# Swapping two VectorE steps in the gating loop of an RWKV-7 output stage, and dropping one TensorE wait

**Trace summary.** The page is one execution under the profiler, slowest core; times in us unless marked ns, Lnnn a source line. Parts: engine busy times, 40 slices in busy tenths (PEclk is TensorE's granted clock), DMA queues, the critical chain, the costliest instruction groups (busy, mean ns, idle before and its releaser), DMA issues. The chain is left out here.

```text
span 2239.3 us, 50033 instructions
## 1 busy us (share of the span) xinstructions
PE 2022.2 (90%) x21448; PEld 1812.9 (81%) x21448; DVE 923.0 (41%) x1521; ACT 642.5 (29%) x1057; POOL 128.1 (6%) x167
## 2 busy tenths in 40 slices
PE   4789889998989999995799989999999899999995
PEld 3656556776989999995699759998864899999995
DVE  5323542223253333335943264544525353333334
ACT  2112334443142212221533333332212132212222
POOL 0001000431000000000000020000223000000000
PEclk7888899999999999997899989999979999999998
DMA  4012400874122232321132000001012223232321
GB/s 124 20 51 77 131 0 4 248 240 154 57 76 84 85 95 76 98 60 36 48 90 80 29 1 3 3 3 41 3 50 72 58 80 89 75 95 84 89 71 40
DMA packets 229236, 158.00 MB, mean 71 GB/s; under 512 B 12504, under 2 KB 221247, under 8 KB 228928
## 3 DMA queue, kind: packets, MB, share of 16 engines
q1 hardware_dynamic: 223412, 136.93, 20.5%
q0 software_dynamic: 5376, 18.36, 2.7%
q10 hardware_dynamic: 268, 0.08, 0.0%
HBM read 149.96 MB, written 5.34 MB: 69 GB/s over the span
## 5 line engine op out<-in xcount | busy, mean ns | idle before, releaser
L311 PE MATMUL ps<-ffn_xh,ffn_wh 128*128 128x280 f32 x1408 | 297.9, 293 | 18.0 <-DVE ffn_xl L1358 13.7
L311 PE MATMUL ps<-ffn_xh,ffn_wl 128*128 128x280 f32 x1408 | 299.2, 294 | 0.0
L311 PE MATMUL ps<-ffn_xl,ffn_wh 128*128 128x280 f32 x1408 | 296.4, 292 | 0.0
L311 PEld LDWEIGHTS ps<-ffn_xh,ffn_wh 128*128 128x128 f32 x1408 | 226.2, 190 | 19.0 <-issue 18.8
L311 PEld LDWEIGHTS ps<-ffn_xh,ffn_wl 128*128 128x128 f32 x1408 | 226.5, 190 | 0.0
L311 PEld LDWEIGHTS ps<-ffn_xl,ffn_wh 128*128 128x128 f32 x1408 | 224.0, 190 | 0.0
L1260 ACT CAST ffn_wh<-wa 128x1024 fp32r<-128x1024 f32 x88 | 91.3, 1041 | 210.0 <-PE ps L311 182.4
L311 PE MATMUL ps<-ffn_hid_h,ffn_wl 128*128 128x280 f32 x704 | 148.3, 292 | 0.0
L311 PE MATMUL ps<-ffn_hid_l,ffn_wh 128*128 128x280 f32 x704 | 147.6, 291 | 0.0
L311 PE MATMUL ps<-ffn_hid_h,ffn_wh 128*128 128x280 f32 x704 | 147.6, 291 | 0.0
L317 DVE TENSOR_TENSOR ffn_wl<-wa,ffn_wh 128x1024 fp32r<-128x1024 f32 x88 | 107.6, 1225 | 88.6 <-ACT ffn_wh L1260 88.6
(11 more groups left out here) (360 smaller groups left out, 3707.8 us busy)
## 6 DMA issues: line engine op xcount, KB each, us to landing
wa<-in_ffn_w_gate SPq DMA_DIRECT2D x44, 512.0 KB, 3.6
wa<-in_ffn_w_up SPq DMA_DIRECT2D x44, 512.0 KB, 3.6
arena<-in_cache SPq DMA_DIRECT2D x77, 160.0 KB, 3.5
wb<-in_ffn_w_down SPq DMA_DIRECT2D x16, 768.0 KB, 4.8
wb<-in_ffn_w_down SPq DMA_DIRECT2D x16, 640.0 KB, 4.4
arena<-in_cache POOLq DMA_DIRECT2D x63, 160.0 KB, 3.5
wb<-in_cache SPq DMA_DIRECT2D x40, 160.0 KB, 3.4
wb<-in_cache POOLq DMA_DIRECT2D x28, 160.0 KB, 3.6
```

What stands on the lines that cost most here:

```text
L311: mm = nc.tensor.matmul(dst[:, s, 0:HALF], a[:, c * width:(c + 1) * width], b[:, c, s * HALF:(s + 1) * HALF], start=first and n == 0, stop ...
```

**Old kernel.**

| what | value |
|---|---|
| time, median of 3 runs | 2243.22 us (2240.99 to 2244.51) |
| the profiled execution's own time | 2240.99 us |
| span of the profiled execution | 2239.3 us |
| TensorE (PE) busy | 2022.2 us, 90% |
| VectorE (DVE) busy | 923.0 us, 41% |
| ScalarE (ACT) busy | 642.5 us, 29% |
| GpSimd (POOL) busy | 128.1 us, 6% |
| mean granted clock of TensorE | 0.949 |

**Task.**

```python
mu = jnp.mean(y, axis=-1, keepdims=True)
var = jnp.mean(jnp.square(y - mu), axis=-1, keepdims=True)
y = ((y - mu) * lax.rsqrt(var + LNX_EPS)).reshape(B, T, D) * lnx_w.astype(f32) + lnx_b.astype(f32)
bonus = jnp.sum(r * k * r_k.astype(f32), axis=-1, keepdims=True) * v
y = y + bonus.reshape(B, T, D)
out = (y * g.astype(f32)).astype(h.dtype) @ w_o
```

**Change tried.** In VectorE's loop, scaling chunk m now comes ahead of gating chunk m-1; it came behind it before. TensorE no longer waits for all 8 chunks to be scaled before the product with `w_o`.

```diff
@@ -2292,7 +2292,6 @@
                     spread_out(m)
                     if m >= 1 and m + 1 < DC:
                         gate(m + 1)
-                pe.wait_ge(scaled, DC)
                 for n in range(DC):
                     cut.multiply(pe, n, 0, DC, gated_h, gated_l, (gated_low, 0) if n == 0 else None)
 
@@ -2358,12 +2357,12 @@
                 for n in range(2):
                     cut.cut_low(dve, n, DC * P)
                 for m in range(DC + 2):
-                    if 1 <= m < DC + 1:
-                        gate(m - 1)
                     if m < DC:
                         dve.wait_ge(var_spread, m + 1)
                         nc.vector.scalar_tensor_tensor(out=split(yv[:, m]), in0=split(yv[:, m]), scalar=vcol("lnx_w", m),
                                                        in1=halves(SPREAD_AT[m % 2]), op0=ALU.mult, op1=ALU.mult).then_inc(scaled, 1)
+                    if 1 <= m < DC + 1:
+                        gate(m - 1)
                     if m >= 2:
                         low(m - 2)
                 for n in range(DC):
```

**After the run.** Run time went up by 0.95%.

The changed kernel takes 2264.86 us (median; 2263.52 to 2267.39), the kernel before 2243.86 us in the same series. The ratio is 1.0095, with a 95% interval of 1.008 to 1.011: 21 us slower, and 3 us above the top of the predicted range.

The account below looks back on a forecast made before the run. The prediction took TensorE to bound the gating loop. Its terms, +8.8 us for the ring and -1.15 us for the earlier product, summed to +7.7 us; with 2 us for the clock it forecast 2252.8 us, range 2248.5 to 2262 us.

Parts of the forecast that it names:

- TensorE bounds the loop before: In the gating loop before the change, TensorE runs gates and spreads almost back to back, 3.73 us a chunk.
- The ring, five laps of 5.5 us, +8.8 us: In the gating loop, the swap makes TensorE and VectorE wait in a circle: 5.5 us per chunk, not 3.73, five times.
- The earlier product, -1.15 us: At the loop's end, the dropped wait lets the product with w_o start once the last spread is issued: -1.15 us.
- The low parts come just in time: At the start of the product with w_o, the low parts of the last chunks arrive just about in time.
- The clock, 2 us: In the loop, TensorE's 1.9 us idle gaps may drop the clock once or several times, 1 to 2 us each; 2 us taken.
- No slack behind the stage: After the loop, the product keeps TensorE busy, so nothing downstream absorbs the shift.
- The strongest way to end not slower: In the loop, waits overlap with TensorE's queued work and only the product's earlier start remains: 2242 us; faster 0.02, same 0.05.

**Why the prediction was wrong: the ring was right, its clock was not.**

The main cause of the measured 21 us: VectorE's scaling of chunk m now stands ahead of its gate of chunk m-1. This closes a ring of waits: TensorE's gate waits for VectorE's gate, which stands behind the scaling, the scaling waits for TensorE's spread, and TensorE issues that spread only behind its gate. A lap, from one scaling to the next, then runs step by step, and the idle gap that it leaves TensorE each time keeps the clock at 1.2 GHz for the whole loop. In the profiled executions the stage, from the first spread to the last addition of the product, grew by 25.8 us, from 79.5 to 105.3. With the same waits and the gap filled by three idle products it grew by 7.2 us, with the clock back at 1.00 within the first lap. So in these executions the ring costs 7.2 us net of the earlier start of the product with `w_o`, and the low clock the other 18.6 us. By the medians the same split is 7.0 us (2250.54 against 2243.58) and about 14 (2264.86 against 2250.54): the profiled execution of the changed kernel was 7.9 us above its median.

Point by point:

- **TensorE bounds the loop before.** Right. It took 3.73 us a chunk and was busy 18.6 of 19.5 us there.
- **The ring, five laps of 5.5 us, +8.8 us.** Right. At full clock, with the three idle products in the gap, the lap was 5.48 us, five of them 27.4 us against 18.9 before, +8.5 us. With the spread put ahead of the gate on TensorE, and the rest of the change left in, the laps were 3.61 us and the kernel 2239.24 us beside 2242.73 before: no loss. VectorE's swap alone, with TensorE's wait for all scalings kept, gave the same laps of 8.75 us and 2275.31 us in its one execution, so the dropped wait has no part in the loss. The idle gap was 1.60 us and not 1.9.
- **The earlier product, -1.15 us.** Right in size at full clock: in the old order with a wait for only seven scalings the stage was 1.2 us shorter. In the changed kernel, at the low clock, it is worth some 1.8 us: from the scaling of chunk 7 to the last addition the kernel took 50.7 us, and 52.6 us with the wait kept.
- **The low parts come just in time.** Right: behind the start of the product, from 1768.2 us on, TensorE was busy 11.8 of 11.8 us.
- **The clock, 2 us.** This is the step that failed. The prediction knew that the clock had stood at 0.50 behind an idle stretch of TensorE at the start of the loop, and took the laps' gaps as one or several such events of 1 to 2 us each. But a gap came every lap and TensorE never left 1.2 GHz: its gate took 4.92 instead of 2.67 us, the spread 2.27 instead of 1.25 us until the scaling. Both lie inside the ring, so each extra microsecond was paid in full, and the lap became 8.75 us. Five laps at 3.27 us more make 16.4 us; the work ahead of the first lap and behind the last makes 2.3 us more. Of these, 1.3 us lie ahead of the first lap and differ between executions (10.8 us in the changed kernel, 9.6 with the swap alone, which is the same work up to there). The term was 18.6 us in the profiled execution and about 14 by the medians, and either alone carries the time out of the range: with 7.2 us for the ring and 2 for the clock the sum was near 2253 us, and with three idle products in the gap the kernel took 2250.54 us.
- **No slack behind the stage.** Right: both kernels took 454 us from the last addition to the end.
- **The strongest way to end not slower**, that waits would overlap with TensorE's queued work, did not occur; TensorE waited 1.60 us for VectorE's gate in all five laps.

How firm is the clock's part? With only the gap ahead of the laps filled, the clock passed the entry at 1.00 and fell to 0.50 within the first lap, behind an idle stretch of 1.6 us, and the kernel took 2267.8 us. With the laps' gaps filled it fell only at the entry, came back within the first lap and stayed at 1.00; the 20 executions with five or three products in the gap took 2245.1 to 2262.0 us, all seven executions of the changed kernel 2263.5 to 2272.8 us. These runs show that filling the laps' gaps gives the time back, and that a fall at the entry isn't needed for the loss. The Trainium skill ("TensorE: Matmul & The Clock Gate", section "HAM oscillation — how this bites in real kernels") describes a loop in which waits for transfers of 3 to 5 us put TensorE back to half clock before every pass. The trace agrees in part: it has 0.50 in every lap, but the waits are for VectorE and only 1.60 us long, and the clock doesn't come back between them. The gap is not all of it, though. In the old order TensorE once ran 36.2 us without any gap at 0.50 (2259.93 us), and in another execution of the same program at 1.00 (2238.31 us). The Trainium skill's same page ("What's actually happening") says that the number of slow matmuls at the start of one kernel varies from run to run. These two executions, in the middle of a kernel, agree in that the slow phase varied. What decides the return in unbroken work stays open, and so does whether the filling products helped by leaving no gap or by being another kind of product than the gates.

**What to carry to other kernels.**

When two engines hand double-buffered results to each other, write down for each wait which instruction must have ended, and look for a circle before swapping two instructions: here one swap turned a lap of 3.7 us into one of 5.5 at full clock, and putting the spread ahead of the gate on TensorE opened it again (3.61 us). Where a new order leaves TensorE a gap in every lap, work out the lap at both clock levels (here 5.48 and 8.75 us) and take the slow one as a case of its own, not as a small surcharge. A few products into a bank that is overwritten anyway can tell the two apart: with three in each gap the kernel took 2250.54 us instead of 2264.86.

**What the runs showed of the hardware.**

- The clock fell from 1.00 to 0.50 behind one idle stretch of 1.6 us, although TensorE had been busy 34.6 of the 34.8 us ahead of it, and stayed there through laps in which TensorE was busy 28.6 of 35.0 us. The prediction had taken such gaps to be mild. In the kernel with the spread ahead of the gate a single idle stretch of 1.07 us was followed by such a fall, and the clock came back after some 3 us of unbroken work.
- Unbroken matmuls don't always bring the clock back: 36.2 us at 0.50 in one execution, 18.0 us at 1.00 in another, for the same program. The stage took 95.2 us in the one and 78.3 in the other, 16.9 of the 21.6 us between their times, so a single time isn't evidence for or against a small change to this loop.
- Three more products in each lap, 1.4 us of extra TensorE work (0.47 us each), made the changed kernel 14 us faster (2250.54 against 2264.86 us).
